# Expert weights in 16 KB rows and 2 MB pieces, with a permuted order of contraction, and gate and up emptied and turned apart

## The diff under test

The ring is now used as 6 chunks of 2 MB (16 KB per partition): 4 of `w_gate_up`, 2 of `w_down`. A partition takes neighbouring rows: of w_gate_up rows 256c + 2p and 256c + 2p + 1, of w_down rows 512c + 4p to 512c + 4p + 3, so that its 16 KB lie in one piece in HBM. Partition p of a matmul's contraction then stands for another feature than before, and what it is multiplied with is put in the same order by the transposes: `turn_tokens` reads every second column, `turn_pre` and the bias transposes every fourth. Semaphores are per chunk (`e_full`, `e_free`). `b_gate_up` is read in rows of 2 KB.

`take_pre` on ACT empties gate only; DVE empties up, ahead of the first accumulation. `turn_pre(q)` turns gate and up separately, each after its own signal, with a scatter or parts of the gather between them; in x = 1 the gather's first parts of both halves come ahead of the turning. DVE waits for each half's turning by itself, and for x = 0 does one accumulation ahead of the activation chain, not two.

```diff
@@ -48,10 +48,10 @@
+GU, CHUNKS = 4, 6
 MIX = 5
 MIX_PANELS = 26
 WO = 4
-RING_USES = [-(-(MIX_PANELS - c) // MIX) if c < MIX else (1 if c < MIX + WO else 0) for c in range(RING)]
 
 LEVELS = [1, 2, 4, 8, 16, 32, 64]
 
...
@@ -375,16 +378,12 @@
 
         def expert_chunk(e, c):
 
-            if c < 8:
-                return w_gate_up[0][e, 128 * c:128 * c + 128, :] if isinstance(e, int) else \
-                    w_gate_up[0][bass.ds(e, 1), 128 * c:128 * c + 128, :].rearrange("e p n -> p (e n)")
-            r = 256 * (c - 8)
-            if isinstance(e, int):
-                return w_down[0][e, r:r + 256, :].rearrange("(k p) n -> p k n", p=128)
-            return w_down[0][bass.ds(e, 1), r:r + 256, :].rearrange("e (k p) n -> p (e k) n", p=128)
-
-        def chunk_dst(c):
-            return slot(c) if c < 8 else slot(c).rearrange("p (k n) -> p k n", k=2)
+            w, r, i = (w_gate_up, 256 * c, 2) if c < GU else (w_down, 512 * (c - GU), 4)
+            rows_of = w[0][bass.ds(e, 1), r:r + 128 * i, :]
+            return rows_of.rearrange("e (p i) n -> p (e i n)", i=i)
+
+        def chunk(c):
+            return ring[:, 4096 * c:4096 * c + 4096]
 
         block = ctx.enter_context(nc.Block())
 
@@ -429,17 +428,18 @@
 
             for i in range(MIX_PANELS - MIX, MIX_PANELS):
                 full(sp, last_use[i])
-                c = i % MIX
-                sp.dma_start(chunk_dst(c), expert_chunk(0, c)).then_inc(wfull[c], 16)
+                if i % MIX in (3, 0):
+                    c = {3: 1, 0: 0}[i % MIX]
+                    sp.dma_start(chunk(c), expert_chunk(0, c)).then_inc(e_full[c], 16)
             full(sp, "wo11")
-            for c in range(MIX, RING):
-                sp.dma_start(chunk_dst(c), expert_chunk(0, c)).then_inc(wfull[c], 16)
+            for c in range(2, CHUNKS):
+                sp.dma_start(chunk(c), expert_chunk(0, c)).then_inc(e_full[c], 16)
 
             def load_expert(e, e_mod):
-                for c in range(RING):
-
-                    sp.wait_ge(wfree[c], e)
-                    sp.dma_start(chunk_dst(c), expert_chunk(e_mod, c)).then_inc(wfull[c], 16)
+                for c in range(CHUNKS):
+
+                    sp.wait_ge(e_free[c], e)
+                    sp.dma_start(chunk(c), expert_chunk(e_mod, c)).then_inc(e_full[c], 16)
 
             with sp.Fori(1, EXPERTS) as e:
                 load_expert(e, e)
@@ -515,8 +515,7 @@
                                x_sample.rearrange("b t d -> (b t) d")[:, 512 * f:512 * f + 512]).then_inc(s_x2, 16)
 
             pool.dma_start(Sg[0:EXPERTS, 0:8, :], b_down[0].rearrange("e (a b) -> e a b", b=128)).then_inc(s_late, 16)
-            pool.dma_start(Sg[:, 8:12, :], b_gate_up[0].rearrange("e (m j) -> (e m) j", j=128)
-                           .rearrange("(g p) j -> p g j", p=128)).then_inc(s_late, 16)
+            pool.dma_start(b_raw, b_gate_up[0].rearrange("e (m j) -> (e m) j", j=512)).then_inc(s_late, 16)
             pool.dma_start(gla_p[0, 0].rearrange("h d e -> (h d) e").rearrange("(n p) e -> p n e", p=128),
                            Slp[:, :, :]).then_inc(out_sem, 16)
             freed(pool, f"gss{HEADS - 1}1")
@@ -965,8 +964,8 @@
             wo(0, 1)
             pe.wait_ge(s_late, 128)
             o = take("bgu")
-            for g in range(4):
-                mm = pe.transpose(o[:, 128 * g:128 * g + 128], Sg[:, 8 + g, :], ident[:, :])
+            for j in range(4):
+                mm = pe.transpose(o[:, 128 * j:128 * j + 128], b_raw[:, j:512:4], ident[:, :])
             done(mm, "bgu")
             turn_h2(2)
             wo(1, 0)
@@ -1000,18 +999,12 @@
                     lhs, rhs = Psel[64 * f:64 * f + 64, 2, :], h2s[64 * f:64 * f + 64, :]
                 return pe.matmul(o[:, :], lhs, rhs, start=(s == TILE_ORDER[0]), stop=(s == TILE_ORDER[-1]))
 
-            def gather(f):
-
-                for s in TILE_ORDER:
-                    mm = gather_part(f, s)
-                mm.then_inc(g_full[7 - f], 1)
-
             def turn_tokens(f):
 
                 o = p3(bank[f], 4, 2 * SLOTS)
                 for k in range(4):
-                    c = 512 * f + 128 * k
-                    mm = pe.transpose(o[:, k, :], xr[:, c:c + 128], ident[:, :])
+                    c = 512 * f + 256 * (k // 2) + k % 2
+                    mm = pe.transpose(o[:, k, :], xr[:, c:c + 255:2], ident[:, :])
                 mm.then_inc(xt_full[f], 1)
 
             place(2)
@@ -1041,29 +1034,28 @@
 
             def gate_up(x, e):
 
-                for c in range(KD):
-                    pe.wait_ge(wfull[c], e * 16 + 16 * (1 + RING_USES[c]))
+                for k in range(KD):
+                    if k % 2 == 0:
+                        pe.wait_ge(e_full[k // 2], e * 16 + 16)
                     for q in range(2):
-                        mm = halves(bank[PRE[q]], xTe[:, c, SLOTS * x:SLOTS * x + SLOTS],
-                                    slot(c)[:, FF * q:FF * q + FF], c == 0, c == KD - 1)
-                    mm.then_inc(wfree[c], 1)
-
-            def turn_pre():
-
-                for q in range(2):
-                    for j in range(4):
-                        mm = pe.transpose(bank[FMB[q]][:, 128 * j:128 * j + 128], pre[:, q, 128 * j:128 * j + 128],
-                                          ident[:, :])
-                mm.then_inc(t_full, 1)
+                        mm = halves(bank[PRE[q]], xTe[:, k, SLOTS * x:SLOTS * x + SLOTS],
+                                    slot(k)[:, FF * q:FF * q + FF], k == 0, k == KD - 1)
+                    if k % 2:
+                        mm.then_inc(e_free[k // 2], 1)
+
+            def turn_pre(q):
+
+                for j in range(4):
+                    mm = pe.transpose(bank[FMB[q]][:, 128 * j:128 * j + 128], pre[:, q, j:512:4], ident[:, :])
+                mm.then_inc(t_full[q], 1)
 
             def down_chunk(x, e, c):
 
-                pe.wait_ge(wfull[c], e * 16 + 16 * (1 + RING_USES[c]))
-                for i in range(2):
-                    k = 2 * (c - KD) + i
-                    mm = halves(bank[DN[x]], hm[x][:, k % 4, k // 4, :], slot(c)[:, D * i:D * i + D], k == 0,
-                                k == FT - 1)
-                mm.then_inc(wfree[c], 1)
+                pe.wait_ge(e_full[c], e * 16 + 16)
+                for i in range(4):
+                    mm = halves(bank[DN[x]], hm[x][:, i, c - GU, :], chunk(c)[:, D * i:D * i + D], c == GU and i == 0,
+                                c == CHUNKS - 1 and i == 3)
+                mm.then_inc(e_free[c], 1)
 
 
             def emptied(banks):
@@ -1074,7 +1066,10 @@
             emptied((6, 7))
             pe.wait_ge(p_ready, 1)
             for f in range(2):
-                gather(f)
+                gather_part(f, 2)
+            for f in range(2):
+                gather_part(f, 0)
+                gather_part(f, 1).then_inc(g_full[7 - f], 1)
             emptied(range(6))
             for f in range(2):
                 pe.wait_ge(xr_done, f + 1)
@@ -1099,33 +1094,40 @@
                 pe.wait_ge(yt_done, n * 2 + 1)
                 pe.wait_ge(gtr_done, n + 1)
                 scatter(0)
+                pe.wait_ge(pre_done[0], n * 2 + 1)
+                turn_pre(0)
                 scatter(1)
-                pe.wait_ge(pre_done, n * 2 + 1)
-                turn_pre()
+                pe.wait_ge(pre_done[1], n * 2 + 1)
+                turn_pre(1)
                 for j in range(2, 5):
                     scatter(j)
                 pe.wait_ge(hm_ready, n * 2 + 1)
-                for c in range(KD, RING):
+                for c in range(GU, CHUNKS):
                     down_chunk(0, n * 2, c)
                 pe.wait_ge(acc_done, n * 5 + 5)
                 gate_up(1, n * 2 + 1)
 
                 pe.wait_ge(p_ready, n + 2)
-                gather(0)
-                pe.wait_ge(pre_done, n * 2 + 2)
-                turn_pre()
-                gather(1)
+                for f in range(2):
+                    gather_part(f, 2)
+                pe.wait_ge(pre_done[0], n * 2 + 2)
+                turn_pre(0)
+                gather_part(0, 0)
+                pe.wait_ge(pre_done[1], n * 2 + 2)
+                turn_pre(1)
+                gather_part(0, 1).then_inc(g_full[7], 1)
+                gather_part(1, 0)
+                gather_part(1, 1).then_inc(g_full[6], 1)
                 pe.wait_ge(gm_ready, n + 1)
                 pe.wait_ge(yt_done, n * 2 + 2)
                 turn_gates()
                 pe.wait_ge(xr_done, n * 2 + 3)
                 turn_tokens(0)
                 pe.wait_ge(hm_ready, n * 2 + 2)
-                down_chunk(1, n * 2 + 1, KD)
+                down_chunk(1, n * 2 + 1, GU)
                 pe.wait_ge(xr_done, n * 2 + 4)
                 turn_tokens(1)
-                for c in range(KD + 1, RING):
-                    down_chunk(1, n * 2 + 1, c)
+                down_chunk(1, n * 2 + 1, GU + 1)
             pe.wait_ge(yt_done, its * 2 + 1)
```

(40 more changed lines are left out.)

## What the kernel has to compute

```python
gu = xblk @ w_gate_up[e] + b_gate_up[e]        # (rows, 1024) @ (1024, 2048)
gate, up = gu[..., :1024], gu[..., 1024:]
gate = minimum(gate, 7.0); up = clip(up, -7.0, 7.0)
hmid = (up + 1.0) * (gate * sigmoid(1.702 * gate))
y = hmid @ w_down[e] + b_down[e]               # (rows, 1024) @ (1024, 1024)
out[tokens] += y * gate_weight
```

## Baseline

| | us |
|---|---|
| median of three executions | 1448.1 |
| the profiled execution, its own time | 1449.76 |
| its span, first to last instruction | 1448.0 |
| PE busy | 1353.4 |
| DVE busy | 405.2 |
| ACT busy | 314.3 |
| the expert loop on PE, from | 481.79 |

### One profiled run, no edit

How to read it: one execution, slowest core, us unless ns; L and a number is a source line. 1 busy time by engine, 2 the same in 40 slices (tenths; PEclk the granted TensorE clock), 3 DMA queues, 4 the chain that set the end, 5 groups by cost and what they waited for, 6 DMA issues and landing times.

```text
span 1448.0 us, 16460 instructions
## 1 busy us (share of the span) xinstructions
PE 1353.4 (93%) x5945; PEld 639.5 (44%) x5945; DVE 405.2 (28%) x764; ACT 314.3 (22%) x560; POOL 30.6 (2%) x67
## 2 busy tenths in 40 slices
PE   7999999989899899999999999999999999999996
PEld 5777878855555333333333333333333333333332
DVE  3437255057014211221122111221112211122113
ACT  2474442130003120211111202112021120211203
POOL 4000000000100000000000000000000000000000
PEclk9999979979997999999999999999999999999999
DMA  9522200114645599999999999999999999999994
GB/s 271 158 85 64 87 30 1 59 65 148 222 160 203 235 397 417 419 418 418 416 417 418 419 418 416 418 418 419 418 416 417 419 418 418 416 418 418 418 418 156
DMA packets 105865, 447.72 MB, mean 309 GB/s; under 512 B 10669, under 2 KB 33273, under 8 KB 73068
## 3 DMA queue, kind: packets, MB, share of 16 engines
q1 hardware_dynamic: 103852, 440.35, 76.3%
q0 software_dynamic: 1984, 6.98, 1.4%
HBM read 442.29 MB, written 5.02 MB: 309 GB/s over the span
## 4 chain that ended last, share of the span: by engine, by line
PE 53%; DMA 23%; SPq 13%; DVE 8%; issue 2%; ACT 1%; DVEq 0%; ACTq 0%
DMA ring<-in_w_gate_up_dram 21%; PE bank L615 20%; PE bank L567 14%; SPq L442 13%; PE bank L1001 4%; PE bank L921 2%; DMA ring<-in_w_up_b_dram 1%; PE bank L1055 1%; PE bank L790 1%; PE bank L629 1%; DVE kb L1822 1%; DVE kb L1818 1%; DVE qb L1818 1%; PE bank L802 1%; DVE cv L1825 1%
## 5 line engine op out<-in xcount | busy, mean ns | idle before, releaser
L615 PE MATMUL bank<-ring,zgb 128*64 128x512 f32 x2560 | 565.5, 595 | 48.1 <-DVE zgb L1825 24.2
L615 PEld LDWEIGHTS bank<-ring,zgb 128*64 128x64 f32 x2560 | 177.8, 137 | 432.6 <-issue 318.9
L567 PE MATMUL bank<-hTb,ring 128*128 128x320 f32 x640 | 183.0, 445 | 1.1 <-DVE hTb L1451 1.1
L1786 DVE TENSOR_TENSOR xbuf<-xbuf,bank 128x512 f32<-128x512 f32 x85 | 58.4, 687 | 328.4 <-PE bank L1036 316.2
L567 PEld LDWEIGHTS bank<-hTb,ring 128*128 128x128 f32 x640 | 124.3, 196 | 53.1 <-issue 4.7
L1818 DVE TENSOR_TENSOR qb<-bank,Sg 128x512 f32<-128x512 f32 x32 | 22.1, 691 | 395.8 <-PE bank L1055 395.8
L615 PE MATMUL bank<-ring,cv 128*64 128x512 f32 x512 | 116.9, 598 | 3.1 <-DVE cv L1825 3.1
L1001 PE MATMUL bank<-h2b,Sl 128*128 128x512 f32 (+1 forms) x204 | 108.3, 653 | 0.0
L1378 ACT COPY zgb<-bank 128x512 f32<-128x512 f32 x32 | 18.8, 586 | 404.3 <-PE bank L615 404.3
L1389 ACT COPY hTb<-bank 64x512 f32<-64x512 f32 x64 | 37.1, 580 | 224.9 <-PE bank L615 223.9
L1036 PE MATMUL bank<-hTb 128*128 128x512 f32 x136 | 65.6, 606 | 0.0
(11 more groups left out here) (377 smaller groups left out, 1024.8 us busy)
## 6 DMA issues: line engine op xcount, KB each, us to landing
ring<-in_w_gate_up_dram SPq DMA_DIRECT2D x256, 1024.0 KB, 20.6
ring<-in_w_down_dram SPq DMA_DIRECT2D x128, 1024.0 KB, 21.5
ring<-in_w_in_dram SPq DMA_DIRECT2D x22, 1024.0 KB, 5.5
ring<-in_w_o_dram SPq DMA_DIRECT2D x4, 1024.0 KB, 9.9
ring<-in_w_up_a_dram SPq DMA_DIRECT2D x2, 1024.0 KB, 5.0
ring<-in_w_up_b_dram SPq DMA_DIRECT2D x2, 1024.0 KB, 12.0
out_dram<-Sg POOLq DMA_DIRECT2D x1, 2048.0 KB, 16.8
xbuf<-in_x_prompt_dram SPq DMA_DIRECT2D x2, 512.0 KB, 3.9
```

The source lines that it names most:

```text
L567: mm = pe.matmul(o[0:m, 0:TOK], w[:, k, c0:c0 + m], rhs[:, k, :], start=(k == 0), stop=(k == kk - 1))
L615: mm = pe.matmul(o[64 * f:64 * f + 64, 0:width], lhs, w[f] if isinstance(w, list) else w[:, width * f:width * f + width], start=start, sto ...
L1786: link(TTo(v, v, bank[SC[j]][:, :], ALU.add), acc_done, n * 5 + i)
```

## Timing with the edit

Change in run time: -1.5%.

The changed kernel takes 1425.82 us (median of four executions, 1424.85 to 1426.87) where the kernel before took 1447.31 in the same comparison (1443.38 to 1448.44): ratio 0.9847, 95% interval 0.9831 to 0.9862, so 20.0 to 24.5 us less. Its profiled execution took 1425.51 us, its span 1423.8. Those of the experiments differ again by a few lines.

What follows compares the result with a forecast made beforehand. The weight stream was taken as the bound, not PE. Rate -22, start -0.8 and tail +0.6 made -22.2 us on the profiled 1449.76, so 1427.6, and 1426 as the median; range 1419 to 1440.

Steps and rivals of the forecast that it cites:

- The bound: Expert loop: the stream of weights sets the pace at 60.24 us a pair; PE alone needs 57.42 and waits.
- The rate: Weight stream: each packet costs a constant, so 16 KB rows take 2.452 us per MB; 22 us less.
- Rival (a): Weight stream: 16 KB rows no faster than 8 KB, only w_down gains 8.3 us; 1439.6 us; chance 0.17 with in-between values.
- rival (b): Weight stream: 16 KB rows go in, or cost as, 4 KB packets, or PE's clock drops; 1465 us; chance 0.07.
- (c): Whole kernel: no change, a coarse start and holes in the loop eat a small gain; chance 0.04.
- The start: Start of the stream: first refill 1.73 us later, low DMA window of 2.5 us closed; net -0.8 us.
- The hole: Stream between 505 and 515 us, at 269 and 363 GB/s before: 2.5 us lost, expected to close.
- The coarser pieces in the loop: Ring refills in the loop: chunks are held longer, but no new hole in the stream.
- The chain between gate/up and down: From gate_up's end to down: odd expert 7.96 to 6.9 us, even 7.04 to 5.6; counts once, at the end.
- The tail: After the last gate/up landing: 16 records instead of 8 add 1.73 us, the shorter chain returns 1.1; net +0.6.
- Strided turning: Transposes reading with a step of four elements: kept at zero; up to double would be 0 to +0.9 us.
- Sum: Whole kernel: -22.2 us on the profiled 1449.76, 1427.6; as a median 1425.9, said as 1426.

Runs made afterwards that it cites:

- e4: Kernel before, with its rows and 1 MB pieces, given only the change's emptying, turning and order of scatters and gathers: 1444.71 us, ratio 0.9972.
- e1: Changed kernel with its 2 MB pieces but the rows of before (8 KB and 4 KB) and contiguous transposes: 1447.99 us, ratio 0.9999.
- e3: Changed kernel's rows and pieces, with emptying, turning and the loop's gather as before: 1427.02 us, ratio 0.9857.
- e2: Changed kernel with 8 KB rows for both weights instead of 16 KB: 1437.77 us, ratio 0.9930.
- e5: Changed kernel with w_gate_up in two pieces of 4 MB, 32 KB rows, w_down as it is: 1424.96 us, ratio 0.9847.
- e6: Changed kernel with only the gather ahead of the loop in the old order, one half after the other: 1427.32 us, ratio 0.9864.
- e7: Changed kernel with the second expert's first w_gate_up and w_down pieces sent as two 1 MB halves: 1424.82 us, ratio 0.9839.

## Review

### Why the prediction was right

**The bound.** Right. e4 shortens a pair on PE by 2.6 us (57.42 to 54.85, early in the loop) and leaves the late pair at 60.26; e1 and e3 divide the gain between rows (all of it) and the rest.

**The rate.** Forecast -22; measured 248 x (2.487 - 2.447) + 120 x (2.556 - 2.447) = 9.9 + 13.1 = -23.0. The step from two packet lengths to a third held: 9 ns a packet between each two lengths, 615 ns for 16 KB where 2 x 314 - 14 was forecast, 428 GB/s. It was no chance: e2 lies on it, and e5 at 32 KB as well (8.8 ns). Rival (a) falls with e2, rival (b) with the packet count, (c) with the verdict. By an estimate from the Trainium skill's rule (DMA: Bandwidth & Descriptors, "Why small descriptors are slow (HBM only)"), 3 cycles a packet, the rate would have given 8.5 us. No run here agrees with it: a packet costs 13 ns by itself and 9 net of the overlap.

**The start.** The sum was near, its parts were not. Forecast -0.8 net. Measured: the last landing came 24.66 us earlier, 23.0 of it rate, so the start gave -1.7. Within it the gather ahead of the loop, which the prediction priced at nothing (it let gate_up begin at 481.79 as before), brought gate_up 3.2 us forward; that is the step that failed, and e6 shows it. Against it, 1.5 us were lost between first gate_up and last restart (23.0 - 21.5, the fall of the time between), and the low clock alone costs more than that: gate_up took 15.65 us where it took 13.95 before. e6 has the old gather and the old 13.95, so it is the case that the prediction reckoned with. There the time between falls by 23.2, the rate and next to nothing else, and the first refill goes 3.85 us behind gate_up (480.91 to 484.76) where 2.13 + 1.73 = 3.86 was forecast. So the later refill was priced right. The hole, which was to close, stays in part: 346 GB/s over 5 us, some 0.9 us, in the changed kernel, 336 in e6. What is left of the -0.8 is -0.2, which is within the 0.7 us by which the changed kernel's own three executions differ. e7 shows what the coarse start costs.

**The coarser pieces in the loop.** Right: no hole, DMA share at 1.00 and more.

**The chain between gate/up and down.** Odd expert: 6.9 forecast, 6.74 measured, but bound by another engine: PE goes from gate_up through gather, turning, gates and tokens to down without an idle moment, and DVE is ready first. The prediction left PE's own work out. At my 0.495 us a record, 12 of the gather, the turning (0.89), the gates (0.42) and the tokens (0.59) come to 7.84 us, later than the 6.9 of DVE. In the kernel before, too, PE stood idle for only 0.19 us ahead of down(1):

```profile
1424.75 1.94 PE L615 MATMUL bank<-ring,cv 128*64 128x512 f32 x8 [0.19 <-DVE cv L1825]
```

So the quicker emptying and turning could give 0.2 us there, and most of the 1.3 comes from the new order of the gather: its 12 records take 1.06 + 0.86 + 2.58 = 4.50 us, where they took 2 x 2.97 = 5.94, because four records with 64 rows now take 1.06. That order was part of the change, but I had priced it at nothing; that the sum came out at 6.9 is luck. No run separates the two. Even expert: 5.6 forecast, 6.04 measured; I left out the 0.05 to 0.2 us between DVE's dependent instructions. A pair on PE: 54.9 forecast, 55.16 measured.

**The tail.** +0.6 forecast; 1400.53 - 1390.14 = 10.39 against 9.95, so +0.44.

**Strided turning.** Kept at zero; measured small. Four transposes take 0.68 and 0.47 us in the changed kernel, 0.59 and 0.44 in e4, where they read contiguously: 0.12 us an expert, hidden but for the last. `turn_tokens`, with a step of two, takes 0.67 where it took 0.59, which I had not priced. The direction is that of the Trainium skill's note on cachelines (SBUF — State Buffer); the size is an eighth of the doubling I had as the upper bound. The Trainium skill's note asks for two or more hits in a 16-byte line for full bandwidth, which a step of two floats gives. The measurement differs from it there: e2 turns `pre` with a step of two in 0.67 and 0.47 us, no faster than with a step of four.

**Sum.** -23.0 + (3.2 forward, 1.5 back) + 0.4 = -24.3, against -24.25 between the two profiled executions and -21.5 between the medians. The hit at 1426 is better than its parts: the traces differ by 2 us more than forecast, and the profiled execution of before lay 2.45 us above the median of the four others, where I had allowed 1.66. In the two later comparisons the medians are 22.7 and 24.0 us apart (1448.58 and 1425.88; 1448.5 and 1424.54).

### What to carry to other kernels

Where a stream of weights sets the pace, take the cost of a packet from two row lengths in the same trace and carry the line on: it held from 4 to 32 KB. Then price the coarseness separately, at the first refill and behind the last landing; at 4 MB it ate what the longer rows gave. A faster chain in the middle of a stream-bound loop is worth its length once, and only as far as the engine it feeds has no other work standing ahead; look at every place where the changed helper is used outside the loop.

### What was not expected of the hardware

A reordering that brings four matmul records with 64 rows together shortened the gather ahead of the loop by 3.9 us. At full clock, in the loop, it is worth 1.4 (4.50 against 5.94 us); at 1.2 GHz 2.0 us came from the four records alone and 1.9 from a clock that rose earlier, of which the lower clock then took 1.7 back inside gate_up. A transposing read with a step of 2 floats cost as much as one with a step of 4: in e2, which turns `pre` with step 2, four transposes take 0.67 and 0.47 us, as with step 4 (0.68 and 0.47), and 0.59 and 0.44 contiguous. The front of the kernel, in all variants much the same code, began its gather anywhere from 465.7 to 470.3 us; differences of 1 to 2 us between variants can't be read from medians of four executions, only from stretches that leave the front out.
